# Prompt attention: one slot of full-array products moves ahead of the first of a round's two turns

### What is the reference?

```python
def softmax_stats(s, mask):
    s = jnp.where(mask, s, NEG)
    m = jnp.max(s, -1, keepdims=True)
    e = jnp.where(mask, jnp.exp(s - m), 0.0)
    den = jnp.maximum(jnp.sum(e, -1, keepdims=True), 1e-30)
    return e / den, (m + jnp.log(den))[..., 0]
...
    s = jnp.einsum('nqhrd,nkhd->nhrqk', qblk, kb).astype(jnp.float32) * scale
    p, lse = softmax_stats(s, mask)
    o = jnp.einsum('nhrqk,nkhd->nqhrd', p.astype(vb.dtype), vb)
...
def compress(x, pe, w1, w2):
...
    for r in range(m):
        proj = jnp.einsum('ncsgd,sdh->ncgh', ch + pe[r][:, None, :], w1[r])
        hsum = hsum + proj[:, r:r + n_cmp]
    return jnp.einsum('ncgh,hd->ncgd', jax.nn.gelu(hsum), w2)
```

### What does the change do?

The first slot of a round stands ahead of the first turn, and the two turns follow each other directly; the second slot follows the second turn as before. The one turn of the compressed scores (`cmp`), which stands in a first slot, now precedes the turn of unit 10; the order of turns and ScalarE's order follow.

```diff
     for t in range(STEPS + 4):
+        if t == C_TURN:
+            t_users.append(("cmp", 0))
         if 0 <= t - 2 < U:
             t_users.append(("unit", t - 2))
-        if t == C_TURN:
-            t_users.append(("cmp", 0))
...
-                if 0 <= t - 2 < U:
-                    take_turned(t - 2)
                 if t == C_TURN:
                     act.wait_ge(t_full, t_index["cmp", 0] + 1)
                     act.copy(c_prob_t[:, :, :], ps[:, 4:6, :]).then_inc(t_out, 1)
+                if 0 <= t - 2 < U:
+                    take_turned(t - 2)
...
             for i in (t - 2, t - 1):
                 if i == 0:
                     pe.wait_ge(m.val_out, m.NVAL)
+                if i == t - 2:
+                    between(t, fills)
                 if 0 <= i < U:
                     turn(i)
-                between(i + 2, fills)
+            between(t + 1, fills)
```

### Where does the old version spend its time?

The page is one execution under the profiler, slowest core; times in us unless marked ns, Lnnn a source line. Parts: engine busy times, 40 slices in busy tenths (PEclk is TensorE's granted clock), DMA queues, the critical chain, the costliest instruction groups (busy, mean ns, idle before and its releaser), DMA issues.

```text
span 1232.6 us, 19651 instructions
## 1 busy us (share of the span) xinstructions
PE 1205.4 (98%) x6846; PEld 955.6 (78%) x6846; DVE 692.1 (56%) x1524; ACT 326.9 (27%) x736; POOL 276.7 (22%) x444
## 2 busy tenths in 40 slices
PE   7999998999899999999999999999999999999999
PEld 6887656888788766767788885888888888888887
DVE  6856365475664533142387705268777888863331
ACT  3423522355445412112121126122121121210000
POOL 6542002344343514323340200221010010100000
PEclk9999999899999999999999999999999999999999
DMA  6532474332334799998514620122222222402240
GB/s 236 199 126 85 136 272 174 92 85 80 96 95 138 228 329 356 306 324 312 214 35 152 262 81 18 52 70 84 86 85 84 71 86 86 155 8 94 94 162 19
DMA packets 83636, 174.59 MB, mean 142 GB/s; under 512 B 11377, under 2 KB 49074, under 8 KB 82642
## 3 DMA queue, kind: packets, MB, share of 16 engines
q1 hardware_dynamic: 67810, 123.79, 29.8%
q10 hardware_dynamic: 11568, 39.06, 8.6%
q0 software_dynamic: 4160, 10.49, 2.6%
HBM read 163.21 MB, written 10.09 MB: 141 GB/s over the span
## 4 chain that ended last, share of the span: by engine, by line
PE 94%; DVE 3%; ACT 1%; issue 1%; DMA 1%; POOL 0%; ACTq 0%; SPq 0%; DVEq 0%; POOLq 0%
PE ps L2993 20%; PE ps L3030 11%; PE ps L1884 10%; PE ps L661 7%; PE ps L1339 7%; PE ps L2699 6%; PE ps L2800 4%; PE ps L2712 4%; PE ps L754 3%; PE ps L1270 2%; PE ps L1256 2%; PE ps L1242 2%; PE ps L650 1%; PE ps L2853 1%; PE ps L653 1%; PE ps L739 1%
## 5 line engine op out<-in xcount | busy, mean ns | idle before, releaser
L2993 PE MATMUL ps<-arena 128*128 128x272 f32 x1120 | 257.1, 392 | 0.7 <-DVE arena L3362 0.7
L2993 PEld LDWEIGHTS ps<-arena 128*128 128x128 f32 x1120 | 212.7, 190 | 44.9 <-DVE arena L3362 1.1
L1884 PE MATMUL ps<-arena 128*128 128x272 f32 x512 | 122.7, 395 | 0.7 <-PE ps L1990 0.7
L3030 PE MATMUL ps<-arena 128*128 128x272 f32 x528 | 121.8, 392 | 0.0
L3030 PEld LDWEIGHTS ps<-arena 128*128 128x128 f32 x528 | 100.3, 190 | 20.7
L1884 PEld LDWEIGHTS ps<-arena 128*128 128x128 f32 x512 | 95.3, 190 | 26.4 <-issue 8.3
L1339 PE MATMUL ps<-arena 128*128 128x128 f32 (+1 forms) x768 | 94.7, 280 | 0.0
L1339 PEld LDWEIGHTS ps<-arena 128*128 128x128 f32 x768 | 91.6, 197 | 0.1
L661 PE MATMUL ps<-arena 128*128 128x272 f32 x392 | 91.4, 393 | 0.0
L661 PEld LDWEIGHTS ps<-arena 128*128 128x128 f32 x392 | 74.2, 190 | 16.3 <-issue 1.3
L2647 ACT ACTIVATE arena<-arena 128x560 f32<-128x560 f32 x44 | 35.4, 849 | 159.6 <-DVE arena L3377 152.9
(11 more groups left out here) (396 smaller groups left out, 1829.8 us busy)
## 6 DMA issues: line engine op xcount, KB each, us to landing
arena<-in_w_close SPq DMA_DIRECT2D x68, 512.0 KB, 3.4
arena<-in_pages_cmp SPq DMA_DIRECT2D x128, 128.0 KB, 2.1
arena<-in_past_va ACTq DMA_DIRECT2D x6, 2048.0 KB, 12.4
arena<-in_w_down SPq DMA_DIRECT2D x16, 704.0 KB, 5.9
arena<-in_past_ka ACTq DMA_DIRECT2D x6, 1792.0 KB, 11.4
arena<-in_w_close ACTq DMA_DIRECT2D x16, 512.0 KB, 6.7
arena<-in_w_proj SPq DMA_DIRECT2D x15, 512.0 KB, 3.6
arena<-in_pages_ks SPq DMA_DIRECT2D x96, 64.0 KB, 4.2
```

Of the source, the lines that this page charges most:

```text
L1884: last_one = pe.matmul(ps[:, gate_bank(q), 0:HALF], ring[:, n % CLOSE_RING, k * P:(k + 1) * P], m.h[:, k, half * HALF:(half + 1) * HALF], ...
L2993: last = pe.matmul(ps[:, bank(f, i), 0:HALF], w[:, k * P:(k + 1) * P], halved[:, rhs, k, :], start=(k == 0), stop=(k == 3))
L3030: last = pe.matmul(ps[:, down_bank(i, j), 0:HALF], w[:, k * P:(k + 1) * P], rhs[:, k, :], start=(k == 0), stop=(k == KH - 1))
```

### What were the times without the change?

| what | value |
|---|---|
| median of 3 runs | 1233.86 us (1232.88 to 1234.93) |
| the profiled execution's own time | 1234.42 us |
| its span | 1232.6 us |
| TensorE busy over the span | 1205.4 us (98%) |
| TensorE's share of the chain that ended last | 94% |
| TensorE busy from 199 to 215 us (the first rounds) | 12.68 of 16.00 us |
| ScalarE busy over the span | 326.9 us (27%) |

### What did the forecast say?

TensorE was taken as the bound, busy 178.64 of 185.00 us. Waits for copies of 13.1 + 8.0 = 21.1 us, less some 3 us, gave 1252 us, 8 times in 10 between 1246 and 1257.

### Did it help?

The kernel now needs 1.9% more time.

The changed kernel takes 1257.66 us (median of 4 runs, 1256.29 to 1258.14), the kernel before 1233.45 us beside it: 24.2 us more, ratio 1.019, 95% interval 1.0174 to 1.0205. The profiled execution took 1256.29 us with a span of 1254.4 us, 21.8 us longer than the span before. So the two traces differ by 2.3 us less than the medians do.

What follows compares the result with a forecast made beforehand.

Steps and rivals of the forecast that it cites:

- the price of a gap: Before each round's second turn, TensorE idles for ScalarE's copy and the hand-over: 13.1 + 8.0 = 21.1 us.
- 0.30 us of hand-over: Between TensorE and ScalarE around each copy: 0.15 us to ScalarE, and the same estimated for the way back.
- The discount of 3 us: Some 3 us come off the sum: TensorE already waits for VectorE in first rounds, and a little idle time stands later.
- counter-case: Idle gaps restore TensorE's granted clock (7 us) and copies overlap more: about 1230 us; faster by over 0.2%, chance 0.02.
- the wait for weighed scores: Before the first turn: its later place could hide this wait, only 0.3 us.
- the later copies: On ScalarE, they push back the exponentials after them; that chain expected to keep narrowly ahead of next round's products; no size.

### Why was the prediction right in the mechanism and low in the size?

**The cause.** A turn is the transposes of one attention unit, a slot a group of products of other work, and a round has two of each. In the kernel before, the first slot's products stood between the two turns of a round and hid ScalarE's copy of the first turn out of the two PSUM banks that both turns use. With the slot moved ahead of the first turn, TensorE stands idle before every second turn until that copy has landed: 24 waits, 18.4 us by the trace, in a stage in which TensorE had been busy for 178.64 of 185.00 us (215 to 400 us of the kernel before). Where the two smaller turns were given a bank each and the order was left as changed, twelve of the waits vanished, and the kernel took 1250.2 us instead of 1257.7. With both slots behind both turns every second turn waited again, for the copy or for its weighed scores, and the kernel took 1270.5 us, so the wait does not come from the slot's place ahead of the first turn. That place is worth little by itself: rounds that lost their wait by a bank of their own were 0.05 or 0.06 us longer than before. The prediction named this cause and the direction.

**The term that was too small is the price of a gap.** The prediction took the copy and 0.30 us of hand-over: 0.67 us for a round whose first turn has two transposes and 1.09 us for one with six, 21.1 us for 24 rounds. Rounds in which nothing else changed grew by 0.79 and 1.21 us, 24.0 us for 24 rounds, which is 2.9 us more. Two errors partly cancel here. The hand-over is 0.03 us to ScalarE and 0.15 us back, 0.12 us less than forecast. But the gap also undoes the overlap of neighbours, which the sum left out: from the start of the first turn to the start of what follows, the changed kernel takes 1.80 us with six transposes, and 0.66 us where products stand directly behind the same six (second slot put between the turns). That is 1.14 us for 0.98 us of idle time, and 0.94 - 0.21 = 0.73 us for 0.55 us with two transposes. Six transposes last 0.82 us by the record, whose ends are modelled, while the next instruction starts after 0.66. The Trainium skill, "TensorE: Matmul & The Clock Gate", section "Step-by-step: what each phase is for", has the drain of one matmul overlap the fill of the next. The trace agrees that neighbours overlap, by 0.16 us here. What is left of a round's growth, 0.06 or 0.07 us, fits the slot's new place, 0.05 or 0.06 us where the wait was gone.

**The discount of 3 us came out at 2.1 us.** The prediction let TensorE's idle time in the first rounds, and a little of it later, absorb part of the gaps. The first two rounds with turns grew by 0.10 and 0.23 us only, 1.7 us less than the price. Of the two waits for VectorE that make up the 3.3 us of idle time which the prediction named there, the larger, before scores, hardly moved (2.67 us before, 2.58 after), while the smaller, the first turn's for its weighed scores (0.65 us before), is gone. Besides, six transposes that ran at a granted clock of 0.50 before, 1.54 us by the record, take 0.82 us. In two later rounds waits of 0.40 and 0.56 us for VectorE are gone, and these rounds grew by 0.33 and 0.27 us instead of 0.79, 1.0 us less. Three rounds with other waits or the half clock in them grew by 0.2 or 0.3 us more than the price, 0.6 us together. So 24.0 - 1.7 - 1.0 + 0.6 = 21.9 us, the 21.9 measured in the stage.

**The clock did not come back.** The prediction's counter-case was that idle time would restore the granted clock. The clock over the span fell, from 0.993 to 0.992 in the profiled run and 0.990 in the three others, which are 1.2 to 1.9 us longer than it. The stretch of half clock near 340 us, before and after, by 4 us (window, its length, busy us of PE, PEld, DVE, ACT and POOL, granted clock, DMA share, GB/s):

```profile
336.00:340.00 4.00, 3.61 (x23) 3.31 (x24) 3.36 (x17) 2.20 (x7) 0.00 (x0) 0.57 0.59 165
340.00:344.00 4.00, 4.00 (x38) 4.00 (x38) 0.00 (x0) 1.14 (x5) 2.39 (x2) 1.00 0.45 132
```

```profile
344.00:348.00 4.00, 1.94 (x12) 1.25 (x14) 3.93 (x14) 2.71 (x9) 1.75 (x3) 0.66 0.45 131
348.00:352.00 4.00, 4.00 (x23) 3.67 (x21) 2.29 (x11) 0.47 (x3) 0.00 (x0) 0.50 0.46 131
```

Clock time short of full is (1 - 0.57) x 4 = 1.7 us before and (1 - 0.66) x 4 + (1 - 0.50) x 4 = 3.4 us after. It is no further term of the sum: TensorE's two waits in this round fell from 3.1 to 2.1 us, and the round grew by 1.38 us, 0.17 above the price of its gap, which is part of the 0.6 us. That the three longer runs owe their 1.2 to 1.9 us to one more such stretch fits their clock, but they have no trace, so it is not shown.

**The size.** 1252 us was forecast, 18 us more; measured were 24.2 us more between the medians, and the range's upper end, 1257 us, was 0.7 us too low. Of the 6 us between, 2.9 are the price of the gaps and 0.9 the discount. The other 2.3 us are the distance of the two traced runs, 21.9 us apart, from the medians, and stay open. The small terms held: the 0.3 us that the prediction quoted as the wait for weighed scores are of the weight loads' row, the transposes themselves had no such wait behind 215 us, and nothing was gained there; the later copies did not delay the next round's products (no wait of products for VectorE in the changed kernel, beyond 0.2 us at the small products of line 1347). Nothing behind the stage gave time back: the stage is 21.9 us longer and the span 21.8.

### What carries over to other kernels?

Independent work between two users of one buffer is not free to move: it is what hides the buffer's return trip, and its loss cost here the copy, the hand-over both ways and the overlap of neighbouring matmuls, once for each pair: 0.73 us with a copy of 0.37 us and 1.14 us with one of 0.80 us. Before such work is moved, look for the instruction that waits on the buffer's release and ask what will stand in front of it then; if the order is wanted all the same, give the second user a bank of its own, which took the wait away in all twelve rounds where it was tried. Idle time that stands elsewhere takes something off such a sum, but here 2.1 us of 24.0: the longest wait, for VectorE, stayed nearly as long as it was (2.67 and 2.58 us).

### What did the runs show of the hardware that was not expected?

- Gaps of 0.55 and 0.98 us, one for each round, left the granted clock at 1.00 from 356 to 455 us. The half clock came after longer waits or several close together: after 2.67 us before 213 us in the kernel before, after 1.32 and 0.79 us before 348 us in the changed one, and, with both slots behind the turns, after 3.27 us before 209 us.
- A gap between transposes cost TensorE 0.16 to 0.18 us more than the idle time in the record (1.14 us for 0.98, 0.73 us for 0.55), as neighbours that follow each other directly overlap in it.
